# Sixteen modulation products per layer moved from the stage after the input projections to between them

### Which function is being tuned?

```python
mod = (jax.nn.silu(c) @ w['w_ada'] + w['b_ada'])[:, None, :]
sh1, sc1, g1, sh2, sc2, g2 = jnp.split(mod, 6, axis=-1)
h = rmsnorm(x, w['ln_mix']) * (1 + sc1) + sh1
q, k, v, qi, ki, wi, z, xbc, dtr, xpool = _split_cols(h @ w['w_in'], IN_SIZES)
...                                   # attention, SSD scan, pooling
x = x + g1 * mix
h2 = rmsnorm(x, w['ln_ffn']) * (1 + sc2) + sh2
ff = (jax.nn.silu(h2 @ w['w_gate']) * (h2 @ w['w_up'])) @ w['w_down']
x = x + g2 * ff
```

### Which lines change?

The sixteen loads of the middle third go to six slots of the projections' result room (`R(8)`, `R(10)` to `R(14)`) that units 8 to 16 fill later. They are issued behind the loads of units 1 to 7 (2 to 7 in layer 0) and multiplied behind units 2 to 7, three behind each of the first five and one behind the last. Six units leave the loop and are written out. ScalarE copies the rows right after the projections' fence; the turn and the columns stay where they were. The weights' room then takes the last third alone, its first six loads right after that fence.

```diff
+        O_ADAI = [R(k) for k in (8, 10, 11, 12, 13, 14)]
...
+                def modulation_in(first, last):
+
+                    for u in range(first, last):
+                        if u > 5:
+                            sp.wait_ge(w_empty, l * ADA_USES + u - 5)
+                        modulation(O_ADAI[u % 6], ada_in[u % 6], l, 2 * KD + u)
+
                 for n in range(N_IN):
...
                     w_in_unit(n)
+                    if n == 1 and l > 0:
+                        sp.wait_ge(unit_used, units.at())
+                        modulation_in(0, 3)
+                    if n == 2 and l == 0:
+                        sp.wait_ge(unit_used, units.at())
+                        modulation_in(0, 3)
+                    if 3 <= n < 7:
+                        modulation_in(3 * n - 6, 3 * n - 3)
+                    if n == 7:
+                        modulation_in(15, 2 * KD)
                 passed(sp, l, 2)
-                for u in range(ADA_EARLY):
+                for u in range(2 * KD):
                     if u > 5:
-                        sp.wait_ge(w_empty, l * ADA_USES + u - 5)
-                    modulation(O_ADAE[u % 6], ada_full[u % 6], l, 2 * KD + u)
+                        sp.wait_ge(w_empty, l * ADA_USES + 2 * KD + u - 5)
+                    modulation(O_ADAE[u % 6], ada_full[u % 6], l, 4 * KD + u)
...
-                with loop(pe, (N_IN - 2) // 2, counts) as i:
+                def modulation_in(u):
+
+                    pe.wait_ge(ada_in[u % 6], l * 16 * ((2 * KD + 5 - u % 6) // 6) + 16 * (u // 6 + 1))
+                    modulate(O_ADAI[u % 6], u // 2, u % 2).then_inc(w_empty, 1)
+
+                for n in range(2, 8):
+                    product(n % 2, A, h_hi, h_lo)
+                    for u in range(3 * n - 6, min(3 * n - 3, 2 * KD)):
+                        modulation_in(u)
+                with loop(pe, (N_IN - 8) // 2, counts) as i:
                     for n in range(2):
                         product(n, A, h_hi, h_lo)
...
-                for u in range(4):
-                    modulation_part(u)
                 pe.wait_ge(s_state, l * 48 + 32)
...
-                for u in range(4, 12):
-                    modulation_part(u)
                 pe.wait_ge(s_pool_w, l * 64 + 64)
                 pe.wait_ge(pooled_ready, l + 1)
...                # the pooling's matmuls
-                for u in range(12, 2 * KD):
-                    modulation_part(u)
                 modulation_turn(l * 3 + KD + 1)
                 ended(pe, l, 4)
...
                 ended(act, l, 2)
 
+                modulation_rows(w_empty, l * ADA_USES + 2 * KD)
                 act.wait_ge(s_small, l * 96 + 96)
...
-                modulation_rows(w_empty, l * ADA_USES + 2 * KD)
                 modulation_columns(1)
                 ended(act, l, 4)
```

More of the change, by code:

```diff
@@ L431, in build @@
         ada_full = [sem(f"ada_full{k}") for k in range(ADA_FIRST)]
+        ada_in = [sem(f"ada_in{k}") for k in range(6)]
         y_scaled, y_last, tok_sums, tok_root, tok_rms = sem("y_scaled"), sem("y_last"), sem("tok_sums"), sem("tok_root"), sem("tok_rms")
@@ L1020, in _, with modulation_part @@
                 Dr.close(mm)
-                def modulation_part(u, into=YB):
-                    pe.wait_ge(ada_full[u % 6], l * (16 * ((ADA_EARLY + 5 - u % 6) // 6)) + 16 * (u // 6 + 3))
-                    modulate(O_ADAE[u % 6], u // 2 % KD, u % 2, into).then_inc(w_empty, 1)
-                for u in range(4):
-                    modulation_part(u)
+                def modulation_part(u):
+                    pe.wait_ge(ada_full[u % 6], l * 16 * ((2 * KD + 5 - u % 6) // 6) + 16 * (u // 6 + 1) + 32)
+                    modulate(O_ADAE[u % 6], u // 2, u % 2, GB).then_inc(w_empty, 1)
                 pe.wait_ge(s_state, l * 48 + 32)
@@ L1105, in _ @@
                     for u in range(2):
-                        modulation_part(2 * KD + 2 * c + u, GB)
+                        modulation_part(2 * c + u)
                 decays(NB, NS, C("upper_s", NS, 0, 0, NS), C("same_batch", NS, 0, 0, NS))
@@ L1114, in _ @@
                 for u in range(2):
-                    modulation_part(4 * KD - 2 + u, GB)
+                    modulation_part(2 * KD - 2 + u)
                 Dr.wait_read()
```

### What did one profiled run look like?

One profiled execution on the slowest core, in us unless ns is written; L12 is line 12 of the kernel. 1 busy time (PEld: TensorE's weight loads), 2 busy tenths in 40 slices (PEclk: granted clock), 3 DMA queues, 4 the chain that ended last, 5 costly groups with the idle time before them and its releaser, 6 DMA issues.

```text
span 3355.3 us, 56577 instructions
## 1 busy us (share of the span) xinstructions
PE 3083.3 (92%) x20269; PEld 2666.6 (79%) x20269; DVE 1637.8 (49%) x3605; ACT 1332.5 (40%) x2432; POOL 264.7 (8%) x332
## 2 busy tenths in 40 slices
PE   7998877787999999999999987778889999999998
PEld 6995533455999999999999763226589999999998
DVE  5445689763732322322664467997446222222234
ACT  4234478564532112122433245876545221211234
POOL 1101411002000000000010013110210000000000
PEclk8998899898999999999999888889789999999999
DMA  6416344015411111111443433320353111111124
GB/s 199 99 32 236 115 154 148 1 52 189 129 48 46 48 44 45 49 44 44 120 105 70 151 124 115 107 63 1 125 166 101 44 46 48 44 46 49 44 71 138
DMA packets 356447, 293.40 MB, mean 87 GB/s; under 512 B 85256, under 2 KB 319174, under 8 KB 355992
## 3 DMA queue, kind: packets, MB, share of 16 engines
q1 hardware_dynamic: 324848, 186.12, 19.2%
q0 software_dynamic: 31120, 104.76, 10.2%
q10 hardware_dynamic: 296, 0.21, 0.0%
HBM read 273.33 MB, written 9.78 MB: 84 GB/s over the span
## 4 chain that ended last, share of the span: by engine, by line
PE 77%; DVE 9%; issue 5%; ACT 5%; DMA 2%; another core or an unknown queue 0%; DVEq 0%; SPq 0%; POOL 0%; ACTq 0%; POOLq 0%
PE bank L795 48%; PE bank L810 11%; PE bank L769 5%; DVE arena L2388 3%; ACT arena L1730 2%; PE bank L1296 2%; PE bank L1270 2%; PE bank L1359 1%; PE bank L1144 1%; DMA weights<-in_w_ada 1%; PE bank L1236 1%; PE bank L851 1%; PE bank L1308 1%; ACT arena L1769 1%; PE bank L891 1%
## 5 line engine op out<-in xcount | busy, mean ns | idle before, releaser
L795 PE MATMUL bank<-h_hi,w_hi 128*128 128x352 f32 x2736 | 882.7, 323 | 6.2 <-DVE w_lo L1924 6.2
L795 PE MATMUL bank<-h_lo,w_hi 128*128 128x352 f32 x2736 | 876.9, 321 | 0.0
L795 PE MATMUL bank<-h_hi,w_lo 128*128 128x352 f32 x2736 | 876.1, 320 | 0.0
L1924 DVE TENSOR_TENSOR w_lo<-weights,w_hi 128x1024 fp32r<-128x1024 f32 x250 | 306.3, 1225 | 604.7 <-ACT w_hi L1485 595.2
L795 PEld LDWEIGHTS bank<-h_hi,w_hi 128*128 128x128 f32 x2736 | 513.2, 188 | 7.1 <-issue 5.1
L795 PEld LDWEIGHTS bank<-h_lo,w_hi 128*128 128x128 f32 x2736 | 514.0, 188 | 0.0
L795 PEld LDWEIGHTS bank<-h_hi,w_lo 128*128 128x128 f32 x2736 | 512.7, 187 | 0.0
L1485 ACT ACTIVATE w_hi<-weights 128x1024 fp32r<-128x1024 f32 x250 | 264.0, 1056 | 432.8 <-PE bank L795 285.3
L769 PEld LDWEIGHTS bank<-arena 128*128 128x128 f32 (+3 forms) x1749 | 211.3, 154 | 174.4 <-issue 112.3
L769 PE MATMUL bank<-arena 128*128 128x128 f32 (+3 forms) x1749 | 288.2, 301 | 48.0 <-ACT arena L1769 15.3
L810 PE MATMUL bank<-g_hi,w_hi 128*128 128x352 f32 (+2 forms) x768 | 255.7, 333 | 16.9 <-DVE g_lo L1971 6.8
(11 more groups left out here) (387 smaller groups left out, 4419.5 us busy)
## 6 DMA issues: line engine op xcount, KB each, us to landing
weights<-in_w_ada SPq DMA_DIRECT2D x64, 512.0 KB, 6.1
weights<-in_w_down SPq DMA_DIRECT2D x48, 512.0 KB, 3.8
weights<-in_w_gate SPq DMA_DIRECT2D x44, 512.0 KB
weights<-in_w_up SPq DMA_DIRECT2D x44, 512.0 KB, 3.9
weights<-in_w_in SPq DMA_DIRECT2D x66, 256.0 KB, 4.1
arena<-in_w_ada SPq DMA_DIRECT2D x32, 512.0 KB, 6.5
weights<-in_w_down SPq DMA_DIRECT2D x32, 448.0 KB, 3.5
weights<-in_w_out SPq DMA_DIRECT2D x96, 128.0 KB, 2.8
```

The source lines that it names most:

```text
L795: mm = pe.matmul(bank[:, 0:TC], wt[:, w], xt[:, x], start=(k + m == 0), stop=(k == n_k - 1 and m == 2))
L1924: dve.tensor_tensor(w_lo[:, w], S(O_W + n % 2 * UNIT, UNIT), w_hi[:, w].bitcast(F32), ALU.subtract).then_inc(unit_lo, 1)
```

### What were the times without the change?

| | before |
|---|---|
| time, median of 3 | 3364.33 us (3353.34 to 3368.24) |
| span of the profiled execution | 3355.3 us |
| TensorE matmul busy | 3083.3 us (92%) |
| VectorE busy | 1637.8 us (49%) |
| ScalarE busy | 1332.5 us (40%) |
| `in_w_ada` to the weights' room | 64 loads of 512 KB, 6.1 us to landing |

### Did it help?

The kernel needs nearly the same time, 0.39% more.

The changed kernel takes 3373.7 us (3365.79 to 3382.1, 20 runs), and the kernel before, timed beside it, 3360.29 us (3353.11 to 3370.35, 20 runs): a ratio of 1.0039, 95% interval 1.0028 to 1.005. The change costs about 13 us.

What follows compares the result with a forecast made beforehand. The prediction took TensorE to bound the projections (174.17 of 175.00 us busy). With 18 us on and 8.8 us off, about 9 us remain as loss: 3371 us expected, between 3354 and 3387 us.

Steps and rivals of the forecast that it cites:

- +18 us in the projections: Projections of both layers: sixteen moved products and six switches of matmul shape add 9.0 us a layer, 18 us in all.
- -8.8 us in the stage behind them: Stage behind the projections, both layers: gains of 5.5 and 4.7 us, less 0.7 us a layer, take 8.8 us off.
- Products between units are not hidden: Projections: whatever TensorE multiplies between units lengthens the stage; sixteen parts add 7.7 us a layer.
- switches between matmul shapes: Projections: six switches of matmul shape cost 1.3 us a layer together, an estimate without a profile row.
- The loads are hidden there: Projections: the sixteen loads are hidden, since TensorE is the bound and DMA runs at 0.31.
- The stage gives back only what VectorE leaves: Stage behind the projections: products and DMA waits leave, but not all their time ends up free; 8.8 us come off.
- pooling's matmuls begin 2.9 us earlier: Stage behind the projections: VectorE's chain lets the pooling start at best 2.9 us earlier in layer 0, 2.1 in layer 1.
- 2.5 us off behind them: Behind the pooling's matmuls: the last four parts (1.93 us) and ScalarE's copy of the rows (0.60 us) leave the path.
- 0.7 us back for a lower clock: Pooling's matmuls: TensorE idles about 9 us before them and starts at a lower clock, costing 0.7 us a layer.

### Why was the prediction right, and what it missed?

The prediction was a small loss: +18 us in the projections, -8.8 us in the stage behind them, about +9 us in all. The measured loss is 13.4 us (3373.7 against 3360.29 us, ratio 1.0039), inside its range and on its side. That the time it named, 3371 us, lies within 3 us of the measured one is in part luck: three executions had put the kernel before at 3364.33 us, twenty put it at 3360.29, and these 4 us hide part of what the forecast loss fell short. (Its own sum of 9.2 us on 3364.33 would give 3373.5 us; the prediction names 3371 without saying from what base.)

**The main cause.** The sixteen products moved into a stretch that TensorE already fills (171.9 of 172.7 us busy at the full granted clock), so each costs its whole time there; the stage that they left ends on VectorE's chain and could give back only part of it. The kernel before, with sixteen such products added between the same units and nothing else changed, took 17 us more (3378.22 against 3361.06 us, ratio 1.0054, 1.004 to 1.0068), its projections 182 us instead of 172.7 in both layers.

**Products between units are not hidden: right, and well sized.** The forecast was 9.0 us a layer: 7.7 us of products and 1.3 us of switches between matmul shapes, the latter an estimate for which it had no row. Layer 1's projections grew by 9.6 us: 7.7 us are products, and 1.9 us lie at the borders, where a unit takes 11.65 to 11.80 us instead of 11.49.

**The loads are hidden there: wrong in layer 0.** The forecast took a DMA share of 0.31 as proof that sixteen more loads cost nothing. Layer 0's projections grew by 13.7 us, 4.1 us more than layer 1's, because unit 3's weights came late. SyncE first waited for the slots of the early loads, so unit 3's load was issued at 82.34 us instead of by 52.4 us, with three early loads ahead of it and three behind; its split began at 93.47 us in place of 83.99. VectorE, which works in program order, then reached the split of unit 4's weights 2.38 us after TensorE needed it, and the unit after the gap ran 13.29 us in place of about 11.7. With layer 0's early loads issued one unit later, and the same bytes moved, layer 0 took 182.1 us and the wait was gone. With the loads kept and fourteen of the sixteen products cut to one column, the stall stayed (3.8 us of wait). The traffic had its part too: with the early loads one unit later the split of unit 4 was still 6.4 us later than without any early load, because VectorE waited longer for the rotary moves, and it was done only 1.0 us before TensorE needed it. The loads' traffic used up the slack and the order on SyncE made the stall; a mean DMA share shows neither. On VectorE's order, the Trainium skill says ("TensorE: Matmul & The Clock Gate", section "Architectural detail: the array is 16× 32×32, not 1× 128×128"): ScalarE and VectorE run strictly first in, first out. The trace agrees: ScalarE's half of unit 4's split was done at 100.19 us, but VectorE stood idle for 7.57 us until the rotary move landed, did the rotary work of 106.99 to 111.56 us, and only then took the split.

**The stage gives back only what VectorE leaves: right in kind.** The forecast let the pooling's matmuls begin 2.9 us earlier in layer 0 and 2.1 us in layer 1, took 2.5 us off behind them, and took 0.7 us back for a lower clock. Measured from the start of the stage's first matmuls (the transposes that turn tokens), from the traces of the two kernels:

| us | layer 0 | layer 1 |
|---|---|---|
| pooling's matmuls begin earlier | 2.8 | 3.8 |
| they take longer | 1.7 | 0.5 |
| from their end to the scan, shorter | 2.8 | 2.8 |
| sum | 3.9 | 6.1 |

A run with neither early loads nor most of the products anywhere had the same 27.3 us in layer 0's stage, so leaving out the early loads as well gives no more. The granted clock carries the difference between the layers. The pooling's matmuls run at a mean of 0.57 in layer 0 and 0.64 in layer 1 after 9.5 and 10 us of idle TensorE, against 0.76 and 0.70 in the kernel before, where products filled the wait. They begin at half the clock in both kernels; in layer 0 it rose after some 2 us before and after some 5 us now. The size of that loss is not fixed: after the same idle time of about 9.5 us, layer 0's pooling took between 5.29 and 6.80 us in the six traces in which TensorE idles there. And in the profiled execution of the kernel before, layer 1's opening transposes ran at 0.67, while those of layer 0, and both of the changed kernel, ran at 1.00; that made VectorE's chain 2 us longer there. Whether these 2 us are a gain of the change or a chance of that execution is open: in all five traces with the sixteen products between the units layer 1's transposes ran at the full clock, in the three without them they did not, but that is one execution each. Without these 2 us layer 1 gives back about 4 us, as layer 0 does. The Trainium skill, same page, section "Part 1: The HAM clock gate", states that the throttled clock is the default and that activity lifts it. The trace agrees: after the idle wait the pooling's matmuls begin at 0.50 and reach 1.00 before they end.

So the forecast's net loss of 9.2 us fell 4.2 us short of the 13.4 us that the stages show: 5.3 us too little on the cost side (23.3 against 18 us), 4.1 us of it layer 0's stall, and 1.1 us too little on the gain side (9.9 against 8.8 us).

**What stays open.** With the products kept and the early loads left out (the middle third of the modulation then has arbitrary values) the kernel came out at ratios of 1.0006 and 1.0009 in two series, the upper bounds 1.0019, although its projections and the stage behind them sum to about 9 us of loss. Some 4 to 7 us must be gained elsewhere, and the profiled executions of these kernels do not show where: outside these stages stretches vary, the SSD scan between 62.9 and 60.4 us in the changed kernel's two layers, and both profiled executions were among the slowest of their kernel (3371.66 and 3376.03 us against medians of 3366.08 and 3363.62). Either the early loads cost a further 0.1 to 0.2% somewhere, or the changed values do something to the time; neither was isolated. One pair of runs speaks against the first: with most of the products cut in both, the kernel with the early loads took 6.0 us more than the one without (3365.31 against 3359.35 us), and layer 0's stall alone is 6.0 us; but the intervals of the two reach some 5 us to either side. It bears on how the total splits, not on the cost of the products, which the kernel before with products added shows by itself.

### What carries over to other kernels?

Before moving work into another stage, ask which engine is full there: DMA had room in the projections (a share of 0.31) and TensorE had none, so the loads could move nearly free and their products could not. Size the gain at the old place by the next chain that will end the stage, not by the waits that disappear. And a load put in front of another on the same engine holds it back by its own wait as well as its length, even at a mean DMA share of 0.3: here the wait for a free slot moved the next load by about 30 us. Put early loads behind the load that is needed first.

### What did the runs show of the hardware that was not expected?

After 1.5 us of the narrow products and a wait of only 2.38 us in the projections TensorE restarted at the spacing of the full clock (0.16 us from matmul to matmul), and 1.2 us later fell to 0.29 us, with a granted clock of 0.51 from 114.2 to 116 us, half of full speed; by 118 us it was back at 1.00. The unit took about 1.6 us longer. So this short wait cost about 4 us in all.

The opening transposes of layer 1's stage ran either at the full granted clock (7.2 us) or at about 0.6 to 0.67 (9.8 us) after the same gap of 0.8 us: slow in the kernel before, with loads alone and with neither, fast in the five traces with all sixteen products between the units. Each is one execution, and what decides it was not found.
